# Second-layer expert weights in runs of 8 KB, and eight transposes in one run

**Profile.** How to read it: one execution, slowest core, us unless ns; L and a number is a source line. 1 busy time by engine, 2 the same in 40 slices (tenths; PEclk the granted TensorE clock), 3 DMA queues, 4 the chain that set the end, 5 groups by cost and what they waited for, 6 DMA issues and landing times.

```text
span 1634.8 us, 20307 instructions
## 1 busy us (share of the span) xinstructions
PE 1558.7 (95%) x6939; PEld 1210.1 (74%) x6940; DVE 1293.7 (79%) x1191; ACT 992.1 (61%) x876; POOL 256.9 (16%) x129
## 2 busy tenths in 40 slices
PE   7999988999399999999999999999999999999995
PEld 4578876567377777777777777777777778777773
DVE  2586045462579999999999999999999999999993
ACT  3523334330267677767776777677767776777672
POOL 0024440200351111111111111111111111111111
PEclk9999999999599999999999999999999999999997
DMA  7113212112579999999999999999999999999990
GB/s 256 52 52 116 97 58 81 52 74 106 204 250 351 373 363 356 352 357 360 361 360 380 371 356 354 363 353 358 367 368 371 357 352 359 357 362 369 367 347 12
DMA packets 98820, 455.93 MB, mean 279 GB/s; under 512 B 15494, under 2 KB 18202, under 8 KB 65930
## 3 DMA queue, kind: packets, MB, share of 16 engines
q1 hardware_dynamic: 88890, 438.74, 70.7%
q0 software_dynamic: 9904, 16.86, 4.2%
HBM read 451.42 MB, written 21.41 MB: 289 GB/s over the span
## 4 chain that ended last, share of the span: by engine, by line
PE 71%; DMA 1%; DVE 1%; issue 0%; ACT 0%; POOL 0%; DVEq 0%; ACTq 0%; POOLq 0%
PE bank L1520 22%; PE bank L1522 22%; PE bank L1521 22%; PE bank L1503 3%; PE bank L1515 1%; DMA xg<-xn_rows,row_in 1%; PE bank L1510 1%; DVE wl L1394 0%; DVE xl L1400 0%; PE bank L1496 0%; ACT wh L1326 0%; POOL out_y L1217 0%; DVE hg L1411 0%; DVE sg L1427 0%; DVE hu L1416 0%
## 5 line engine op out<-in xcount | busy, mean ns | idle before, releaser
L1394 DVE TENSOR_TENSOR wl<-ring,wh 128x2048 fp32r<-128x2048 f32 x384 | 859.6, 2285 | 56.0 <-ACT wh L1326 56.0
L1326 ACT ACTIVATE wh<-ring 128x2048 fp32r<-128x2048 f32 x381 | 712.0, 1912 | 82.6 <-PE bank L1522 82.6
L1520 PE MATMUL bank<-wh,xh 128*128 128x512 f32 x1024 | 411.3, 402 | 1.7 <-DVE xl L1400 1.7
L1522 PE MATMUL bank<-wh,xl 128*128 128x512 f32 x1024 | 405.3, 396 | 0.0
L1521 PE MATMUL bank<-wl,xh 128*128 128x512 f32 x1024 | 405.1, 396 | 0.0
L1520 PEld LDWEIGHTS bank<-wh,xh 128*128 128x128 f32 x1024 | 192.7, 188 | 53.6 <-issue 7.9
L1522 PEld LDWEIGHTS bank<-wh,xl 128*128 128x128 f32 x1024 | 192.6, 188 | 47.4
L1521 PEld LDWEIGHTS bank<-wl,xh 128*128 128x128 f32 x1024 | 192.7, 188 | 44.5
L1520 PE MATMUL bank<-wh,ah 128*128 128x512 f32 x512 | 211.7, 413 | 0.1
L1522 PE MATMUL bank<-wh,al 128*128 128x512 f32 x512 | 202.9, 396 | 0.0
L1521 PE MATMUL bank<-wl,ah 128*128 128x512 f32 x512 | 202.9, 396 | 0.0
(11 more groups left out here) (248 smaller groups left out, 1573.8 us busy)
## 6 DMA issues: line engine op xcount, KB each, us to landing
ring<-in_w_exp SPq DMA_DIRECT2D x384, 1024.0 KB, 8.3
ring<-in_w_in SPq DMA_DIRECT2D x6, 2048.0 KB, 8.5
x_sb<-in_x SPq DMA_DIRECT2D x8, 512.0 KB, 4.2
ring<-in_w_out SPq DMA_DIRECT2D x2, 2048.0 KB, 9.4
ring<-in_w_proj_a SPq DMA_DIRECT2D x1, 2048.0 KB, 7.5
ring<-in_w_proj_b SPq DMA_DIRECT2D x1, 2048.0 KB, 7.5
xn_rows<-rows_sb SPq DMA_DIRECT2D x4, 512.0 KB, 2.6
out_y<-x_sb SPq DMA_DIRECT2D x4, 512.0 KB, 13.3
```

The costliest lines, as they stand in the source:

```text
L1326: act.activation(wh[:, w, :], ring[:, q, :], ACT.Copy).then_inc(wh_set, 1)
L1394: dve.tensor_tensor(wl[:, w, :], ring[:, q, :], wh[:, w, :].bitcast(F32), ALU.subtract).then_inc(wl_set, 1)
L1520: pe.matmul(bank, high, wh[:, w, cols], start=False, stop=False)
L1522: return pe.matmul(bank, low, wh[:, w, cols], start=False, stop=stop)
```

**Starting point.**

- median of three runs: 1638.22 us (1637.05 to 1640.02)
- profiled execution: 1636.46 us, span 1634.8 us
- TensorE (PE) busy: 1558.7 us, 95% of the span
- VectorE (DVE) busy: 1293.7 us, 79%
- ScalarE (ACT) busy: 992.1 us, 61%
- GpSimd (POOL) busy: 256.9 us, 16%
- DMA: 455.93 MB in 98,820 packets, mean 279 GB/s
- packets from 2 KB to under 8 KB: 47,728 (65,930 under 8 KB less 18,202 under 2 KB)

**Task.**

```python
xb = x_pad[tok]                                   # up to 128 rows of 1024, float32
hb = xb @ w_exp1[e] + b_exp1[e]
hg = jnp.minimum(hb[:, :D_EXPERT], SWIGLU_LIMIT)
hu = jnp.clip(hb[:, D_EXPERT:], -SWIGLU_LIMIT, SWIGLU_LIMIT)
act = (hu + 1.0) * (hg * jax.nn.sigmoid(SWIGLU_ALPHA * hg))
y = act @ w_exp2[e] + b_exp2[e]
return y * g[:, None].astype(y.dtype)
```

**Change tried.** The second layer's weights are loaded in another order of rows. Before, a unit held rows p and 128 + p of its 256 rows in partition p, as two pieces of 4 KB. Now partition p holds rows 2p and 2p + 1, one piece of 8 KB. The rows of the matrix are the summed index of the product, so the transposed activation has to come in the same order: `transpose_act` takes every second column of a block of 256, first the even and then the odd ones, where `transpose_half` takes 128 neighbouring ones. The transposes of the gathered rows, four ahead of the second layer's first two units and four ahead of its last two, now all stand ahead of the first unit.

```diff
             def w2_rows(e, q):
-                return w_exp2[bass.ds(e, 1), 2 * q * P:2 * (q + 1) * P, :].rearrange("a (k p) n -> p (a k) n", p=P)
+                return w_exp2[bass.ds(e, 1), 2 * q * P:2 * (q + 1) * P, :].rearrange("a (p k) n -> p (a k) n", k=2)
...
+            def transpose_act(half):
+
+                for k in range(4):
+                    pairs = sg[:, (4 * half + 2 * (k // 2)) * P:(4 * half + 2 * (k // 2) + 2) * P]
+                    last = pe.transpose(banks[6 + half][:, k * P:(k + 1) * P],
+                                        pairs.rearrange("p (c two) -> p c two", two=2)[:, :, k % 2], ident[:, :])
+                last.then_inc(aT_ready, 1)
...
                     if not turn0 and k == 2:
                         pe.wait_ge(act_set, e)
                         for half in range(2):
-                            transpose_half(sg, half, aT_ready)
+                            transpose_act(half)
...
                 products_h(e)
                 pe.wait_ge(al_set, e * 2)
                 pe.wait_ge(gathered, e * 16 + 32)
-                transpose_half(xg, 0, xT_ready)
-                products_y(e, KD, range(0, 2))
-                transpose_half(xg, 1, xT_ready)
-                products_y(e, KD, range(2, 4))
+                for half in range(2):
+                    transpose_half(xg, half, xT_ready)
+                products_y(e, KD, range(4))
             pe.wait_ge(act_set, NE)
             pe.wait_ge(xl_set, 2 * NE + 2)
             for half in range(2):
-                transpose_half(sg, half, aT_ready)
+                transpose_act(half)
```

**Estimate beforehand.** The prediction took TensorE to bound the expert stage, with the weights arriving ahead of it. Its terms summed to 0 to -0.3 us on 1638.2 us, giving 1638.0 us, no change, in a range of 1634.5 to 1644.0 us.

**Outcome.** Change in run time: +0.13%.

The change makes the kernel slower by a little: 1639.58 us in the median of 20 runs (1637.20 to 1642.83) against 1637.93 us in 20 runs of the kernel before (1633.81 to 1640.02). The ratio is 1.0013, with a 95% interval of 1.0007 to 1.0019, or 1.1 to 3.1 us.

The account below looks back on a forecast made before the run.

Parts of the forecast that it names:

- TensorE sets the pace of the expert stage: Expert stage: TensorE busy 959.64 of 960 us at granted clock 1.00, so only changes to its stream move the time.
- The 8 KB pieces bring nothing: Weight loads: longer runs halve the pieces of a third of the weight traffic; no engine waits for it, 0 us.
- The merged transposes bring nothing: Gathered rows' transposes: one boundary fewer per expert saves 0.00 to 0.01 us, 31 times, at most 0.3 us.
- The stride is free: Activation's 256 transposes, reading every second element: if the stride is free, they keep 0.11 us each.
- The strongest case for slower: Activation's 256 transposes: strided f32 read slows weight loads, 0.11 to 0.17 us each, 15 us, giving 1653; slower by over 0.2%: 0.18.

**Why the prediction was wrong.**

The main cause of the measured loss is the read of every second float in the weight loads of the activation's transposes. With that read alone, in the kernel before, a turn of the expert loop took 36.387 us instead of 36.299, and the kernel 1639.58 us against 1636.59 us for the kernel before in the same series, a ratio of 1.0018 (1.0009 to 1.0027). With all of the change but that read, a turn took 36.307 us and the ratio was 1.0004 (0.9995 to 1.0013).

I had forecast 1638.0 us and no difference. The time, 1639.58 us, lies in the range that I gave and within 0.2% of before, but the kernel is slower by more than its uncertainty, 1.1 to 3.1 us, and my sum was 0 to -0.3 us. The range held because the term that I missed is small, not because anything in my working excluded it. Point by point:

- **TensorE sets the pace of the expert stage: held.** It is busy for 960.00 of 960 us after, at a granted clock of 1.00. That is also why a cost of a hundredth of a microsecond per transpose comes through to the end.
- **The 8 KB pieces bring nothing: held.** The packets fall from 98,820 to 82,436, and a unit lands after 7.2 us instead of 8.3. Only a part of that is the pieces' doing: with the transposes merged and the pieces still 4 KB it was 7.5 us. With the stride in both kernels and nothing merged, the longer pieces brought it from 8.2 to 7.6 us. With merge and long pieces but no stride, a turn was the same 36.307 us as with the merge alone, so none of this reached the time. Weights that already come in time aren't worth having sooner.
- **The merged transposes bring nothing: held in size, not in sign.** I had counted on 0.00 to 0.01 us less a turn; the merge alone cost 0.007 us, 0.2 us over 31 turns, and beside the strided read 0.013 us (36.400 against 36.387). Eight transposes take twice the time of four (0.87 and 0.44 us), so there was no boundary cost to save.
- **The stride is free: the step that failed.** I let each transpose keep its 0.11 us and so set this term of the sum to zero, without a row that showed a strided weight load. Measured, the load went from 140 to 209 ns, and the transposes start 120 ns apart where it was 108 to 109. The matmul's record grew by as much, 283 - 272 = 11 ns. Over eight transposes that is 0.09 us, the turn's 0.088; over 31 turns that is 2.7 us of the 3.1 us that the turns lost.
- **The strongest case for slower: right cause, wrong size.** I had put an added load time on the path in full, from 0.11 to 0.17 us for each of 256 transposes, 15 us. The 0.11 us was the distance between two transposes and not the load, which took 0.14 us, and the 0.17 us came from no row. The load did grow by about as much (0.07 us), but only 0.011 us of it shows. In the records the loads overlap one another: each takes 209 ns and they start 120 ns apart. A longer load isn't a longer pace; the distance between the starts has to be looked at.

The Trainium skill, "SBUF — State Buffer", section "Specifications (TRN2)", says of the 16-byte lines that an access pattern needs "≥2 hits per line for full bandwidth". By that rule every second float, two to a line, would read as fast as neighbouring ones. The runs here disagree: 209 ns against 140 at a stride of two, and no more than that at a stride of four, one float to a line. The measurement decides.

The turns alone lose 3.1 us, and the whole kernel lost 1.65 us between the medians of 20 runs (1.1 to 3.1 us). In the two profiled executions the span grew by 4.0 us: 2.3 us had come up by the second issue of `bias_now`, the small load that each turn of the expert loop issues once (494.83 to 497.14), nearly all of it in code ahead of the expert loop that the change doesn't touch, 2.9 us in the 29 turns after it, and the part behind the last issue was 1.2 us shorter. That last part is the clock. TensorE stands idle there for 3.77 us (3.68 after), until VectorE has written `sel_y`, and then forms its last 48 products, the first of them at the lower of its two clocks. The stretches of those products before, after, with the stride of two alone, and with all of the change but the stride (behind the busy times stand the granted clock, the DMA share and GB/s):

```profile
1604.50:1618.40 13.90, 13.89 (x48) 10.75 (x48) 2.15 (x1) 0.00 (x0) 0.04 (x1) 0.81 0.13 19
```

```profile
1609.90:1622.40 12.50, 12.42 (x48) 9.69 (x48) 2.12 (x1) 0.04 (x1) 0.01 (x1) 0.91 0.14 21
```

```profile
1608.55:1621.10 12.55, 12.54 (x48) 9.73 (x48) 2.15 (x1) 0.00 (x0) 0.03 (x1) 0.90 0.14 21
```

```profile
1605.80:1619.70 13.90, 13.90 (x48) 10.79 (x48) 2.14 (x1) 0.00 (x0) 0.02 (x1) 0.81 0.13 19
```

The same 48 products take 13.90 us at a granted clock of 0.81 and 12.50 us at 0.91. This goes with the slower turn in all eight traces. In the four kernels that read with a stride of two or four they take 12.5 to 12.8 us, at a clock of 0.88 to 0.91. In the other four, the stride of eight among them, they take 13.8 to 13.9 us at 0.81 to 0.82. So the end of the kernel gives back 1.2 of the 2.9 us that the 29 turns lose, and the 1.7 us that are left are about what the 20 runs measured. That every execution of a kernel ends like its profiled one isn't shown, and with the stride of two alone the whole time rose by more (3.0 us). Why the clock comes back earlier is open. In the same four traces the last products also start latest, at 1607.4 us or later against 1606.4 or earlier, and no run separates that from the stride.

What stays open is why the stride costs what it does. It is not the distance: loads took 209 ns at a stride of two floats and at four, but 191 ns at eight, and a turn 36.387, 36.373 and 36.313 us. Nor is it the odd starting columns. At a stride of two the reads start at an even and an odd column in turn, and in the trace the last four loads of a run of eight take 209 ns whichever it is.

**What to carry to other kernels.**

In a stage where TensorE never waits, a layout that helps the DMA has nothing to give, and what it does to the distance between TensorE's starts comes through to the turn, here 11 ns on each of eight transposes: price the side effect of a new order on the engine that sets the pace, not the gain on the one that doesn't. Where a loop runs the same turn many times, compare the length of a turn in the traces: here single turns stayed within 0.01 us of their mean, so that 0.1 us a turn was plain, while the totals of one kernel scattered by 6 us. But a turn isn't the whole time: in the profiled execution the changed kernel got 1.2 us back behind its last turn.

**What the hardware showed that I had not expected.**

A weight load of 128 x 128 floats for a transpose took 140 ns from neighbouring columns, 209 ns from every second or every fourth, and 191 ns from every eighth. The matmul's record grew only by 11 ns at two and four, and by 2 ns at eight (283 and 274 against 272). A load of 191 ns is all but free here, with a turn of 36.313 us against 36.299, and one of 209 ns isn't (36.387 us).

Merging eight transposes into one run, with nothing else changed, let a 1 MB unit of weights land 7.5 us after its issue instead of 8.3. That is 0.8 us, where pieces of 8 KB without the merge brought 0.6 us (7.6 against 8.2 us). Why was not tried, and no turn got shorter by it.
